# Value transposes placed between the products of the first query block, and the values kept in other space

### What does this kernel compute?

```python
def qkv_proj(h, w_qkv, b_qkv):
    B, T, _ = h.shape
    qkv = h @ w_qkv + b_qkv
    ...
    return q, k, v

def sink_attention(q, k, v, bias, valid, sinks):
    s = jnp.einsum('bnqhgd,bnkhd->bnhgqk', q, k,
                   preferred_element_type=jnp.float32) * (HEAD_DIM ** -0.5)
    s = s + bias
    ...
    p = jax.nn.softmax(jnp.concatenate([s, sink], axis=-1), axis=-1)[..., :-1]
    return jnp.einsum('bnhgqk,bnkhd->bnqhgd', p.astype(v.dtype), v)
```

### What does the change do?

`VN` moves from offset 0 to 8,192 of the raw buffer, where query blocks 2 and 3 are written later. The generator of query products is made before the turns: 16 products (one group) are issued ahead of the first turn and 6 after every turn, 82 in all; the last 14 of the block are issued after VectorE's clearing operations. ScalarE's wait for `t_pb` keeps its place in the text, and so comes ahead of these last 14 only.

```diff
-        VN = carve(UBraw, 0, (128, 2, NX), BF16)
+        VN = carve(UBraw, 8192, (128, 2, NX), BF16)
...
         DVE.emit(nc.vector.memset(VT, 1.0))
         sync(DVE)
+
+        qg = q_gen()
+        pump(qg, 16)
         for i in range(11):
             v_turn(i)
+            pump(qg, 6)
         t_v = DVE.tick()
...
         t_pb = DVE.tick()
         ACT.wait(t_pb)
-        qg = q_gen()
-        pump(qg, 96)
+        pump(qg, 14)
         PE.wait(t_v, t_cache, t_pb)
```

### Where does the old version spend its time?

One profiled execution on the slowest core, in us unless ns is written; L12 is line 12 of the kernel. 1 busy time (PEld: TensorE's weight loads), 2 busy tenths in 40 slices (PEclk: granted clock), 3 DMA queues, 4 the chain that ended last, 5 costly groups with the idle time before them and its releaser, 6 DMA issues.

```text
span 3248.6 us, 55216 instructions; the slowest of 8 cores (3227.3 to 3248.6 us)
## 1 busy us (share of the span) xinstructions
PE 3008.2 (93%) x21834; PEld 1808.1 (56%) x21834; DVE 1178.7 (36%) x2585; ACT 674.0 (21%) x1413; POOL 266.1 (8%) x438
## 2 busy tenths in 40 slices
PE   1279998999999999999999989999999999999997
PEld 0045555455555555555555556666666666666664
DVE  0433334633144022140321749934232323131417
ACT  1222223423000000000001658833100000000012
POOL 0000001001000000000000113301000000000000
PEclk9589998999999999999999999989999999999999
DMA  9947675544776777777774222233342533433443
GB/s 196 195 87 151 127 136 106 152 84 85 126 126 116 117 127 126 125 125 126 126 129 78 43 59 60 55 61 70 66 78 50 94 74 70 78 75 69 78 76 110
DMA packets 78910, 327.74 MB, mean 101 GB/s; under 512 B 20849, under 2 KB 39921, under 8 KB 44465
## 3 DMA queue, kind: packets, MB, share of 16 engines
q0 software_dynamic: 41200, 283.66, 50.3%
q1 hardware_dynamic: 37458, 40.54, 4.2%
HBM read 593.07 MB, written 10.19 MB: 186 GB/s over the span
## 4 chain that ended last, share of the span: by engine, by line
PE 85%; DVE 5%; DMA 2%; ACT 2%; issue 2%; SPq 2%; another core or an unknown queue 1%; DVEq 0%; POOL 0%; ACTq 0%; POOLq 0%
PE ps L308 85%; SPq L303 2%; DVE X L317 1%; DMA X<-xT 1%; DMA UBraw<-UBraw 1%; ACT SCR L311 1%; DVE SCR L689 1%; ACT HB L311 1%; DVE SCR L314 1%; DVE X L314 1%; DVE UBraw L1302 0%; DMA kT_o<-UBraw 0%; DVE SCR L494 0%; ACT UBraw L311 0%
## 5 line engine op out<-in xcount | busy, mean ns | idle before, releaser
L308 PE MATMUL ps<-HB,RING 128*128 128x384 bf16 (+2 forms) x11712 | 1926.5, 325 | 38.7 <-ACT HB L311 18.0
L308 PEld LDWEIGHTS ps<-HB,RING 128*128 128x128 bf16 x11712 | 1138.8, 98 | 777.9 <-issue 80.9
L308 PE MATMUL ps<-UBraw,RING 128*128 128x384 bf16 (+3 forms) x5248 | 815.9, 313 | 1.9 <-ACT UBraw L311 0.7
L308 PEld LDWEIGHTS ps<-UBraw,RING 128*128 128x128 bf16 x5248 | 493.4, 98 | 303.3 <-issue 20.3
L317 DVE SCALAR_TENSOR_TENSOR X<-ps,MOD,X 128x16 f32<-128x16 f32 (+2 forms) x1120 | 453.8, 447 | 438.1 <-PE ps L308 435.7
L314 DVE TENSOR_TENSOR UBraw<-ps,SCR 128x384 bf16<-128x384 f32 (+2 forms) x264 | 144.4, 547 | 1163.6 <-PE ps L308 1160.1
L311 ACT ACTIVATE SCR<-ps 128x384 f32<-128x384 f32 (+4 forms) x314 | 155.6, 496 | 1755.5 <-PE ps L308 1721.8
L311 ACT ACTIVATE SCR<-X 128x384 bf16<-128x384 f32 (+3 forms) x224 | 135.2, 608 | 251.7 <-DVE X L317 245.7
L308 PE MATMUL ps<-SCR,ONESB 128*32 128x296 bf16 (+3 forms) x368 | 86.3, 340 | 69.6 <-ACT SCR L311 65.9
L128 POOL DMA_DIRECT2D RING<-wgu x88 | 46.7, 531 | 1135.9 <-PE ps L308 1135.8
L308 PE MATMUL ps<-RING,SCT 128*32 128x512 bf16 x768 | 61.5, 409 | 64.9 <-DMA RING<-wmod 42.5
(11 more groups left out here) (107 smaller groups left out, 1124.7 us busy)
## 6 DMA issues: line engine op xcount, KB each, us to landing
RING<-wmod POOLq DMA_DIRECT2D x96, 1024.0 KB, 15.7
RING<-wgu POOLq DMA_DIRECT2D x88, 1024.0 KB, 9.0
RING<-wdn POOLq DMA_DIRECT2D x40, 1024.0 KB, 9.1
RING<-wpw POOLq DMA_DIRECT2D x24, 1024.0 KB, 13.8
RING<-wqkv POOLq DMA_DIRECT2D x10, 1024.0 KB, 8.8
X<-xT SPq DMA_DIRECT2D x4, 2368.0 KB, 53.8
RING<-wo POOLq DMA_DIRECT2D x8, 1024.0 KB, 9.1
X<-xT SPq DMA_DIRECT2D x8, 768.0 KB, 4.3
```

The source lines that it names most:

```text
L308: return PE.emit(nc.tensor.matmul(out, lhsT=lhsT, rhs=rhs, start=start, stop=stop, **kw))
```

### What were the times without the change?

| what | value |
|---|---|
| time, median of 3 runs | 3247.97 us (3246.31 to 3249.29) |
| profiled execution, its own time | 3249.67 us |
| span of its slowest core (7) | 3248.6 us; cores 3227.3 to 3248.6 |
| TensorE busy | 3008.2 us, 93% of the span |
| VectorE busy | 1178.7 us, 36% |
| ScalarE busy | 674.0 us, 21% |
| chain that ended last | TensorE 85%, VectorE 5%, DMA 2%, ScalarE 2%, issue 2%, SyncE's queue 2% |

### What did the forecast say?

TensorE's value turns and ScalarE's wait behind the key store bounded the stretch before attention; TensorE bounds later stages. Products of 14.5 us plus transposes of 2.1, then clearing, put attention 8 us earlier: 3240 us, 3236 to 3245 in 8 of 10 cases.

### Faster or slower?

Change in run time: -0.22%.

| what | before | after |
|---|---|---|
| median of 18 runs each | 3250.51 us | 3245.64 us |
| ratio after to before | | 0.9978, 95% interval 0.9969 to 0.9987 |
| profiled execution, its own time | 3249.67 us | 3244.4 us |
| spans of the cores | 3227.3 to 3248.6 us | 3220.4 to 3243.4 us |

Some executions of either kernel were disturbed and took up to 3760 us; the ratio leaves them out, the medians do not. The ratio is 7.2 us of 3250.5 (0.22%, 4.2 to 10.1 by its interval): faster, though by little.

The account below looks back on a forecast made before the run.

Parts of the forecast that it names:

- 8 us less: First transpose to first attention product: attention starts at about 1906.3 us against 1914.2, and all behind it moves up.
- a gain of over 0.2%: Whole kernel: faster by over 0.2% with chance 0.72, within 0.2% with 0.24, slower with 0.04.
- both limits: Before attention: value turns ping-pong with VectorE; ScalarE, idle 15.0 us, awaits clearing behind the key store until 1898.2.
- the new end: Before attention: clearing starts at 1901.4, takes up to 4.3 us; ScalarE's last group 1905.7, first attention product about 1906.3.
- TensorE at full speed throughout the stretch: Query products and transposes: 33,792 columns take 14.5 us, 22 transposes add 2.1; TensorE done at 1904.2 from 1887.6.
- the price of a low clock: Stretch before attention: a granted clock that stays low costs 2 to 4 us of the gain.
- The bias loads: First steps: loads issued at 1901.4 take 10.7 us, the clock drops; about 3255 us, slower with chance 0.04.

### Why was the prediction right?

The forecast was 8 us less, 3240 us from 3247.97. The measured ratio of 0.9978 makes that time 3240.8 us. That the two lie within 1 us is in part luck: by the ratio's interval the time could be 3237.9 to 3243.8 us, and the stretch gave 6.7 us, not 8. The forecast gave a chance of 0.72 to a gain of over 0.2%; the measured 0.22%, with an interval of 0.13 to 0.31%, does not settle which side of that line it lies on. Point by point:

**The main cause.** TensorE had two limits side by side in the stretch from the key store to the first attention product, and the change took away both. Query products in the value turns alone, with ScalarE still waiting for the clearing before any write-out, measured 1.000 of the kernel before (0.9983 to 1.0016) and a stretch of 28.5 us against 26.4. The wait moved alone, with the turns in one go, measured 0.9999 (0.9987 to 1.0011) and 25.2 us. Together they measured 0.9978 and 19.7 us, 6.7 us less, and the mean of the eight cores' spans fell by 6.8 us over all executions that the ratios count. The reason is that products in the turns fill only two banks, and then nothing is won unless ScalarE may empty them; and an early ScalarE wins little when the products start 7.8 us late.

**What the forecast had right.** It named both limits: VectorE's copies between the transposes, and ScalarE idle for 15.0 us behind a store of 10.7 us. It also had the new end: the clearing would start behind the last copy and not at the landing of the store, with the first attention product 18.7 us after TensorE's start. The clearing did begin behind the last copy on core 7, and from the end of that copy to the last write-out it took 4.3 us (1901.94 to 1906.28), as forecast; the store had landed some 4 us before. The two cores at full clock took 18.3 us from TensorE's start to the first attention product (core 4: 1883.57 to 1901.88). ScalarE's idle time came from its order of work, since a wait in its stream holds back all that stands behind it. The Trainium skill, "TensorE: Matmul & The Clock Gate", section "Architectural detail: the array is 16× 32×32, not 1× 128×128", calls the queues of ScalarE and VectorE strictly first in, first out; the trace agrees, with a first write-out held back for 15.04 us by a wait that the changed kernel puts behind it.

**What was mis-sized.** The forecast counted TensorE at full speed throughout the stretch. TensorE was to be done 16.6 us after its start. Core 4 took 16.1 us (1883.57 to 1899.69), and core 7 took 17.8 (1887.20 to 1904.99), its clock having been granted at 0.59 for 4 us behind the pause of 2.22 us ahead of the first product. Six of the eight cores were like core 7, with stretches of 20.2 us against 18.5 on the other two, whose gain was the 8.0 us forecast (26.3 and 26.6 before). So the mean gain in the stretch was 6.7 us and not 8. The forecast had named 2 to 4 us as the price of a low clock; it was 1.7. With 16 products put into that pause the clock stayed at 1.00 on all eight cores of the profiled execution and the stretch was 17.8 us.

**What was feared and did not come.** The bias loads, issued behind the last copy, were to be late and stop the first steps. VectorE took its first bias at 1908.11 us on core 7, behind the first attention products (1907.18 to 1907.93) and not behind a load. The second pause of 2.2 us did let the clock fall, to 0.83 over the first 10 us of attention on all eight cores, where it had been 1.00 before. It cost next to nothing: from the first attention product to the end the cores took 1334.4 to 1334.9 us, against 1333.7 to 1334.9 before. With 16 products put into the first pause the second was followed by a fall on four cores only, and these took 1334.7 to 1335.1 us from there to the end, the other four 1334.8 to 1335.1.

### What carries over to other kernels?

Where one engine waits on two things side by side, the chain of waits shows only the one that came last; taking it away alone gives back no more than its lead over the other, here 1.3 of 6.7 us. Before products are moved into a gap, count the buffers that they fill and look at what must empty them: two banks were full after 32 products, and the engine that empties them stood behind a wait that belonged to a later step. When the time of the whole kernel varies between executions by more than the gain, compare the stretch between two events of the same core, on all cores, and the mean of the cores' spans over many executions.

### What did the runs show of the hardware that was not expected?

A pause of the same length had two outcomes. With the change all eight cores paused 2.2 us ahead of the first product; on six the granted clock then averaged 0.72 over the 6 us behind the key store's issue, and on two it was 1.00. Another kernel, with only 32 products in the turns and the same work up to there, had the same pause (2.22 to 2.24 us) and the fall on two of eight. Filling the pause kept the clock at 1.00 on all eight. The second pause, of 2.19 us, was followed by a fall (0.83 over the next 10 us) on all eight cores with the change, and on four of eight with the first pause filled. What decides between the two outcomes no run here shows. The Trainium skill, "TensorE: Matmul & The Clock Gate", section "What's actually happening", says that a block which watches how busy TensorE has been lets through one of two clocks, 1.2 or 2.4 GHz. The traces agree in the two levels: the windows of 4 us between 1888 and 1896 in the kernel before show 0.50 on core 7, and 1.00 is granted in the long runs of products; a mean in between is of a window with a change of level inside (with the change, core 7's 0.59 from 1888 to 1892 us is 0.50 up to 1891.0 and 1.00 from 1891.3).

The cores come in pairs that do not keep step. In the profile before, cores 0, 3, 5 and 6 issued the key store at 1866 to 1872 us, and their partners 1, 2, 4 and 7 at 1884 to 1888; after, it was 1865 to 1871 and 1883 to 1889. Which one of a pair is late changes between executions: with only the turns filled it was core 0 (1883.8 against 1867.9 on core 1). That lag of some 15 to 23 us in these two profiles (6 to 25 us over all five) arises ahead of the stretch, and the core with the latest key store ended last in each of the five. No run here looked for its cause.
